# Twelve tiles per ranked unit, four buffers for stage and gathered rows, and dot products that begin in the first table

### Which function is being tuned?

```python
q = (xt @ w_pq).reshape(t, PK_HEADS, 2, PK_DQ // 2)
scores = jnp.einsum('thpc,hpnc->thpn', q, sub_keys)
s1, i1 = lax.top_k(scores[:, :, 0], PK_TOPK)
s2, i2 = lax.top_k(scores[:, :, 1], PK_TOPK)
...                                   # 256 sums of pairs, the best 16 of them
gates = jax.nn.softmax(top_s, axis=-1)
pre = jnp.einsum('tkd,td->tk', expert_u[i_blk], x_blk)
act = jax.nn.gelu(pre, approximate=False) * g_blk
out = jnp.einsum('tk,tkd->td', act, expert_v[i_blk])
```

### What does the change do?

A unit of ranking holds 12 tiles instead of 8, with a tile in more of the pauses of the ranking; the first two units are ranked among the last 16 tiles of the query projection. The stage has four buffers, and each is filled two tiles ahead. Gathered rows have four slots from the fifth step of v's rows on, two of them in a part of the activations that the second half of the second table now reads first (`SECOND_ORDER`). The dot products begin 22 tiles before the end of the first table and stop at tile 118 of the second; the weighted sums go from tile 132 to 252 instead of 136 to 250. Cut to its core:

```diff
-UNIT_TILES = 8
+UNIT_TILES = 12
 WEIGH_UNITS = 2
 WEIGHINGS = TB * PK_HEADS // WEIGH_UNITS
 GATE_TILES = 4
 WEIGH_TILES = WEIGH_UNITS * UNIT_TILES + GATE_TILES
 WEIGH_ROUNDS = WEIGH_TILES // 4
+LAST_WEIGH = WEIGH_TILES * (WEIGHINGS - 1) + GATE_TILES
...
+SECOND_ORDER = ((0, 4, 4), (4, 8, -4), (8, G_BLOCKS, 0))
...
+AHEAD = 2
+FEW_SLOTS = 4
+FEW_PAIRS = 8
...
+        stages = [stage[:, 0, 0:2 * MANY], stage[:, 1, 0:2 * MANY], act_pair[:, 0, 0:2 * MANY], act_pair[:, 1, 0:2 * MANY]]
...
+        def few_slot(n, q):
+            m = 2 * (n - FEW_STEPS) + q
+            if m < FEW_PAIRS:
+                return q, n + 1
+            m -= FEW_PAIRS
+            return m % FEW_SLOTS, m // FEW_SLOTS + 1 + (FEW_STEPS + FEW_PAIRS // 2 if m % FEW_SLOTS < 2 else 0)
...
+        few_sum = x_few
+        few_slots = [few_rows[:, 0:TILE], few_rows[:, TILE:D], region(4608, TILE), region(4608 + TILE, TILE)]
+        v_cols = [small[:, 0:8 * MANY].rearrange("p (b t) -> p b t", b=8), region(CHUNKS * MANY - 2048, 8, MANY)]
...
+            def stage_chunk(v, r, c, first=False):
+                if not first:
+                    hold(act, "act", lo_used, T_V + v - 3)
+                act.activation(stages[c][:, 0:MANY].unsqueeze(1), experts[:, ds(4 * r + c, 1), :],
+                               ACT.Copy).then_inc(stage_hi_ready, 1)
+            def value_round(half, i, here, following, first=False):
                 for c in range(4):
                     v = CHUNKS * half + 4 * i + c
-                    if not (first and c < 2):
-                        hold(act, "act", lo_used, T_V + v - 1)
-                    act.activation(stage[:, c % 2:c % 2 + 1, 0:MANY], experts[:, ds(4 * i + c, 1), :],
-                                   ACT.Copy).then_inc(stage_hi_ready, 1)
                     round_tile(act, T_V + v, c % RAW, c % SPLIT, T_V // RAW + CHUNKS // RAW * half + i)
                     if first and c < 2:
                         gelu_chunk(CHUNKS - 2 + c, c)
-            value_round(0, 0, first=True)
-            with act.Fori(1, CHUNKS // 4) as i:
-                value_round(0, i)
-            FEW_GELU_ROUND = 1
-            with act.Fori(0, FEW_GELU_ROUND) as i:
-                value_round(1, i)
+                    if c < 4 - AHEAD:
+                        stage_chunk(v + AHEAD, here, c + AHEAD)
+                    elif following is not None:
+                        if half == 0 and c == 4 - AHEAD and i is not G_BLOCKS - 1:
+                            hold(act, "act", gated, i + 2)
+                        stage_chunk(v + AHEAD, following, c + AHEAD - 4)
...
+                    tile(0)
...
+                    for n, _ in enumerate(sixteen([key_in[:, k] for k in range(2)], [key_work[:, k] for k in range(2)],
+                                                  [key_top[:, k] for k in range(2)], [key_index[:, k] for k in range(2)])):
+                        tile(1 + n)
+                    tile(3)
...
+            def query_tile(u, k):
+                n = PQ_CHUNKS + UNIT_TILES * 2 // 3 * u + 2 * (k // 3) + k % 3
+                if k % 3 < 2:
+                    rest_tile(dve, *tile_at(T_PQ, 0, 4, n)[:3])
+                    if n % 2 == 1:
+                        take_query(n // 2 - 1, (n // 2 - 1) % 2)
+            dve.wait_ge(scores_ready, TB)
+            for u in range(WEIGH_UNITS):
+                choose(u, lambda k: query_tile(u, k))
+            rest_tile(dve, *tile_at(T_U, 0, 4, 0)[:3])
+            take_query(PQ_CHUNKS - 1, 1)
+            weigh(0)
+            dve.wait_ge(scores_ready, 8)
+            for w in range(1, WEIGHINGS):
+                with dve.Fori(0, WEIGH_UNITS) as u:
+                    choose(WEIGH_UNITS * w + u, lambda k: expert_tile(w, u, k))
                 weigh(w)
...
-            FEW_CHUNK = CHUNKS - 8
-            plain(WEIGHINGS * WEIGH_TILES // 2, FEW_CHUNK)
+            FEW_CHUNK = CHUNKS - 16
+            plain(LAST_WEIGH // 2, FEW_CHUNK)
...
+                slot, landed = few_slot(n, q)
+                rows_in = few_slots[slot]
+                dve.wait_ge(few_landed[slot], 16 * landed)
...
-            FEW_U_FROM, FEW_U_TO, FEW_V_FROM, FEW_V_TO = 2, 127, 136, 250
+            FEW_U_FROM, FEW_U_TO, FEW_V_FROM, FEW_V_TO = -22, 118, 132, 252
...
+            for i in range(FEW_CHUNK // 2 + 2, CHUNKS // 2):
+                for k in range(4):
+                    rest_tile(dve, *tile_at(T_U, i, 4, k)[:3])
+                    if k % 2 == 1:
+                        take_pre(2 * i + (k - 3) // 2, (k - 3) // 2 % 2)
+                    few_work(4 * i + k - 2 * CHUNKS)
...
+            def stage_rest(v):
+                p, c = v % CHUNKS // 4, v % 4
+                r = p if v < CHUNKS else p + next(moved for start, stop, moved in SECOND_ORDER if start <= p < stop)
+                dve.wait_ge(stage_hi_ready, v + 1)
+                dve.tensor_tensor(stages[c][:, MANY:2 * MANY].unsqueeze(1), experts[:, ds(4 * r + c, 1), :],
+                                  stages[c][:, 0:MANY].unsqueeze(1).bitcast(F32), ALU.subtract).then_inc(stage_lo_ready, 1)
             def value_tile(half, i, c):
                 v = CHUNKS * half + 4 * i + c
-                dve.wait_ge(stage_hi_ready, v + 1)
-                dve.tensor_tensor(stage[:, c % 2:c % 2 + 1, MANY:2 * MANY], experts[:, ds(4 * i + c, 1), :],
-                                  stage[:, c % 2:c % 2 + 1, 0:MANY].bitcast(F32), ALU.subtract).then_inc(stage_lo_ready, 1)
                 rest_tile(dve, T_V + v, c % RAW, c % SPLIT)
+                if v + AHEAD < 2 * CHUNKS:
+                    stage_rest(v + AHEAD)
...
+                    slot, _ = few_slot(n, q)
+                    m = 2 * (n - FEW_STEPS) + q
+                    if m >= FEW_PAIRS + FEW_SLOTS:
+                        pool.wait_ge(few_done, 2 * n + q - FEW_SLOTS + 1)
+                    elif m >= FEW_PAIRS + 2:
+                        pool.wait_ge(stage_lo_ready, CHUNKS + 14)
+                    elif n >= 1:
                         pool.wait_ge(few_done, 2 * n + q - 1)
-                    pool.indirect_dma_start(few_rows[:, q * TILE:(q + 1) * TILE], None,
-                                            table.rearrange("e (h f) -> (e h) f", h=2),
+                    pool.indirect_dma_start(few_slots[slot], None, table.rearrange("e (h f) -> (e h) f", h=2),
                                             bass.IndirectOffsetOnAxis(ap=few_index[:, q, r:r + 1], axis=0)
-                                            ).then_inc(few_landed[q], 16)
+                                            ).then_inc(few_landed[slot], 16)
...
```

More of the change, by code:

```diff
@@ L171, in build @@
         ids = small[:, 0:2 * P].bitcast(U32).rearrange("p (q u r) -> p q u r", q=2, u=PK_HEADS)
-        few_sum = small
+        stages = [stage[:, 0, 0:2 * MANY], stage[:, 1, 0:2 * MANY], act_pair[:, 0, 0:2 * MANY], act_pair[:, 1, 0:2 * MANY]]
         def region(start, *shape):
@@ L443, in build @@
         scores_quad = region(28672, 4, 2, TB, 2 * P)
[L444 to L450, removed]
+        key_in, key_work = region(26624, 2, P), region(26880, 2, P)
+        cand, cand_work = region(27136, TOPK, TOPK), region(27392, TOPK * TOPK)
+        picked = region(27648, 2, TOPK, TOPK)
+        key_top, key_index = region(28160, 2, TOPK), region(28192, 2, TOPK).bitcast(U32)
+        key_index_f = region(28224, 2, TOPK)
+        best, best_index = region(28256, TOPK), region(28272, TOPK).bitcast(U32)
+        best_index_f, ranks_f = region(28288, TOPK), region(28320, 2, TOPK)
         best_all = region(22528, 16, TOPK)
@@ L480, in build @@
                                                         sem("few_read"))
-        few_rows_in, x_few_ready, few_landed = sem("few_rows_in"), sem("x_few_ready"), [sem(f"few_landed{b}") for b in range(2)]
+        few_rows_in, x_few_ready, few_landed = sem("few_rows_in"), sem("x_few_ready"), [sem(f"few_landed{b}") for b in range(FEW_SLOTS)]
         few_done, few_pre, few_gelu = sem("few_done"), sem("few_pre"), sem("few_gelu")
@@ L574, in _, with value_block @@
             v_tiles = v_table.rearrange("(p c) (h f) -> h c p f", c=CHUNKS, h=2)
-            def value_block(j, half=0):
+            def value_block(j, half=0, moved=0):
                 for k in range(RAW):
                     n, slot, _, _ = tile_at(T_V + CHUNKS * half, j, RAW, k)
-                    load_tile(sp, n, slot, v_tiles[half][ds(j * RAW + k, 1)].rearrange("a p f -> (a p) f"))
+                    load_tile(sp, n, slot, v_tiles[half][ds((j + moved) * RAW + k, 1)].rearrange("a p f -> (a p) f"))
             for tb in range(TB):
@@ L592, in _ @@
                 value_block(G_BLOCKS - 2 + buf)
-            with sp.Fori(0, G_BLOCKS) as m:
-                value_block(m, half=1)
+            for start, stop, moved in SECOND_ORDER:
+                with sp.Fori(start, stop) as m:
+                    value_block(m, half=1, moved=moved)
             stream(T_PLE, w_ple, 0, 1)
@@ L812, in _ @@
             for w in range(WEIGHINGS):
```

(107 more changed lines are left out.)

21 lines of the change are left out of this document (9 added, 12 removed).

### What does the profiler show before the change?

How to read it: one execution, slowest core, us unless ns; L and a number is a source line. 1 busy time by engine, 2 the same in 40 slices (tenths; PEclk the granted TensorE clock), 3 DMA queues, 4 the chain that set the end, 5 groups by cost and what they waited for, 6 DMA issues and landing times.

```text
span 2222.1 us, 38375 instructions
## 1 busy us (share of the span) xinstructions
PE 2093.5 (94%) x12266; PEld 1886.0 (85%) x12266; DVE 1651.4 (74%) x2501; ACT 1066.5 (48%) x1445; POOL 751.5 (34%) x423
## 2 busy tenths in 40 slices
PE   7999999979999999999999999999999998898997
PEld 7888878978888888888899899989898988888875
DVE  6885777965557888888865567888888777777755
ACT  6543665234445444444444444545454444444454
POOL 0121000000000788888888821223322233333000
PEclk9999997999999999999999999999999999999998
DMA  5754558035555777777787767999998788888554
GB/s 193 254 187 160 189 180 313 1 137 194 180 171 170 186 191 187 191 190 189 189 211 210 217 208 266 334 335 342 335 331 304 253 283 284 305 293 283 171 175 138
DMA packets 171859, 496.19 MB, mean 223 GB/s; under 512 B 48625, under 2 KB 49041, under 8 KB 169873
## 3 DMA queue, kind: packets, MB, share of 16 engines
q1 hardware_dynamic: 117056, 413.39, 57.0%
q0 software_dynamic: 51200, 67.25, 11.0%
q10 hardware_dynamic: 3536, 14.78, 1.9%
HBM read 476.31 MB, written 19.04 MB: 223 GB/s over the span
## 4 chain that ended last, share of the span: by engine, by line
PE 60%; DVE 14%; DMA 11%; DVEq 6%; issue 5%; ACT 4%; ACTq 0%; SPq 0%
PE ps L249 18%; PE ps L254 10%; PE ps L1826 8%; DMA arena<-in_v_table,few_index 7%; PE ps L275 5%; PE ps L269 5%; PE ps L270 5%; DVE lo L229 4%; PE ps L1831 4%; DMA arena<-in_u_table,few_index 3%; ACT hi L223 3%; DVEq L1280 2%; DVE gate_in_sb L1397 1%; DVE arena L1392 1%; PE ps L351 1%
## 5 line engine op out<-in xcount | busy, mean ns | idle before, releaser
L229 DVE TENSOR_TENSOR lo<-raw,hi 128x1024 fp32r<-128x1024 f32 x724 | 891.3, 1235 | 357.8 <-ACT hi L223 318.2
L223 ACT ACTIVATE hi<-raw 128x1024 fp32r<-128x1024 f32 x724 | 762.7, 1055 | 620.6 <-PE ps L249 359.8
L249 PE MATMUL ps<-act_pair,hi 128*128 128x448 f32 (+1 forms) x2816 | 657.5, 376 | 11.7 <-issue 5.9
L1569 POOL DMA_INDIRECT gate_map<-gate_in_sb x256 | 486.9, 1902 | 434.2 <-DVEq L1356 356.5
L249 PEld LDWEIGHTS ps<-act_pair,hi 128*128 128x128 f32 x2816 | 506.3, 190 | 63.0 <-ACT hi L223 7.4
L1826 PE MATMUL ps<-stage,hi 128*128 128x448 f32 x2048 | 474.0, 374 | 42.5 <-DVE stage L1431 41.1
L1826 PEld LDWEIGHTS ps<-stage,hi 128*128 128x128 f32 x2048 | 371.0, 191 | 78.5 <-DVE stage L1431 50.2
L254 PEld LDWEIGHTS ps<-act_pair,lo 128*128 128x128 f32 x2816 | 365.9, 191 | 58.7 <-DVE lo L229 46.2
L254 PE MATMUL ps<-act_pair,lo 128*128 128x224 f32 (+1 forms) x2816 | 384.7, 279 | 16.3 <-DVE lo L229 14.7
L1831 PEld LDWEIGHTS ps<-stage,lo 128*128 128x128 f32 x2048 | 272.7, 194 | 7.2
L1831 PE MATMUL ps<-stage,lo 128*128 128x224 f32 x2048 | 272.1, 276 | 0.0
(11 more groups left out here) (244 smaller groups left out, 1306.6 us busy)
## 6 DMA issues: line engine op xcount, KB each, us to landing
raw<-in_expert_u SPq DMA_DIRECT2D x256, 512.0 KB
raw<-in_v_table SPq DMA_DIRECT2D x256, 512.0 KB
raw<-in_w_in_cols SPq DMA_DIRECT2D x64, 512.0 KB
raw<-in_w_in_rows SPq DMA_DIRECT2D x48, 512.0 KB
raw<-in_w_out SPq DMA_DIRECT2D x32, 512.0 KB
raw<-in_w_pq SPq DMA_DIRECT2D x32, 512.0 KB
raw<-in_w_gate SPq DMA_DIRECT2D x32, 512.0 KB
gate_map<-stage SPq DMA_DIRECT2D x1, 14336.0 KB, 41.2
```

The lines of the kernel that those rows point to most:

```text
L223: act.activation(hi[:, use, :], raw[:, slot, :], ACT.Copy).then_inc(hi_ready, 1)
L229: dve.tensor_tensor(lo[:, use, :], raw[:, slot, :], hi[:, use, :].bitcast(F32), ALU.subtract).then_inc(lo_ready, 1)
L249: mm = pe.matmul(first_tokens(out_ap), hi[:, use, d8 * P:(d8 + 1) * P], first_tokens(act_pair[:, d, :]), start=(d == 0), stop=False)
L1569: pool.indirect_dma_start(gate_map, bass.IndirectOffsetOnAxis(ap=place[0:n, unit, r:r + 1], axis=0), gates_out[0:n, unit, r:r + 1], None, ...
```

### How fast was the old version?

| what | before |
|---|---|
| median of 3 runs, us | 2223.75 (2223.36 to 2226.78) |
| the profiled execution: its own time, its span, us | 2223.96, 2222.1 |
| TensorE busy with matmuls | 2093.5 us, 94% |
| VectorE busy | 1651.4 us, 74% |
| ScalarE busy | 1066.5 us, 48% |
| GpSimd busy | 751.5 us, 34% |
| mean granted TensorE clock | 0.978 |
| bytes moved | 496.19 MB, mean 223 GB/s |

### What happened to the run time?

The edit saved 4.5% of the run time.

| | before | after |
|---|---|---|
| median, us | 2224.19 (2223.36 to 2226.78, 4 runs) | 2125.29 (2124.42 to 2125.95, 4 runs) |
| ratio to before | 1 | 0.9553, 95% interval 0.9537 to 0.957 |
| profiled span, us | 2222.1 | 2123.1 |
| TensorE busy | 2093.5 us, 94% | 2050.7 us, 97% |
| mean granted clock | 0.978 | 0.984 |

What follows compares the result with a forecast made beforehand. TensorE was taken to bound both expert tables, with VectorE close behind. Gains and losses of 40 - 5 + 27 + 15 = 77 us led to a forecast of 2148 us, range 2120 to 2184.

Steps and rivals of the forecast that it cites:

- The first table: Ranking in the first table: twelve tiles per unit spread each weighing over 28 tiles instead of 20, gaining 40 us.
- The query projection: Query stage: the first weighing moves here, its second half gets two units in 16 tiles, losing some 5 us.
- The second half of the second table: There, four slots for rows and four stages filled two tiles ahead take both waits off the path, gaining 27 us.
- The first half: Second table, first half: dot products every 2.19 tiles instead of 1.95 give the two-slot gather time, gaining 15 us.
- The scatter in time: Scatter of the gates: begun near 680 us, it ends near 1255, before the first dot product at about 1270.
- The feared stop of VectorE: At the first dot product: scatter past 1320 us stops VectorE 50 us or more, toward 2235 us; slower 0.04.
- the drops that were feared from denser work: Granted clock, in the same slower case: denser work brings further drops that eat every gain, for 2235 us; slower 0.04.

### Why was the prediction right, and where its sizes were off?

**The main cause.** The largest part of the 98.9 us is the first table, which went from 697.9 to 656.2 us because VectorE's ranking was cut into shorter pieces between more tiles. With eight tiles per unit put back at the old places, and everything else as changed, the first table took 694.4 us and the kernel 2162.88 instead of 2125.29 us. The second part, almost as large, is the second half of the second table (40.1 us), and 24.8 us of that is the gather's loop through two slots.

**The first table: 40 us forecast, 41.7 us measured.** The argument was that a tile needs 2.52 us where nothing intrudes, that the stage lost 55 us (52, since its start was read one tile too early), that VectorE's work between two tiles outlasts the two split buffers, and that a weighing's load of 60 to 67 us fits under 28 tiles (70.6 us). The trace after shows 2.52 us from tile to tile right through the ranking, and the run with eight tiles brought the 55.4 us per weighing back, where 20 tiles make 50.5. The load came out a little below the estimate: from 850 to 1100 us, inside the ranking, VectorE was busy for 84% of the time after, or 59.3 us per weighing. Before it was busy for 86%, or 47.9 us per weighing, which is under the 50.5 us of 20 tiles. So the sum of VectorE's busy time was not what was too large; the chain of waits leaves TensorE at single stretches of VectorE's work and of its sequencer's waits between two tiles, as the forecast said. Right in mechanism and in size; whether more tiles or their places did it is not separated.

**The query projection: 5 us of loss forecast, none measured.** From its first tile to the first tile of the first table it was 94.78 us in both traces (577.53 to 672.31 and 581.37 to 676.15). A tile of that stage costs 2.79 us of TensorE, and two units' work spread over sixteen of them stayed under it.

**The second half of the second table: 27 us forecast, 40.1 us measured.** This is the step that failed in size. "I count 27 us" was a fraction of the waits that the profile named: 48.2 us of VectorE for rows, 29.3 us of TensorE for staged remainders. The runs showed another sum. The gather with two slots is a loop of transfer (about 8.7 us), weighted sum (1.28 us) and issue (about 0.3 us), about 10.1 us for two halves on average. So the 64 halves take 323 us, and the tiles in which no sums are taken come on top at 2.51 us each. The traces before and after split the same way: it was 32.8 and 21.6 us up to the third sum, 316.9 and 292.1 us from there to the last sum, and 20.0 and 15.9 us from the last sum on. So 24.8 us came from the loop and 15.3 us from the six tiles that now lie inside the stretch of the sums. Putting two slots back cost 19.4 us; with them, taking the sums from tile 136 to 250 as before cost 16.2 us more; two stage buffers cost 6.8 us alone. The three make 42.4 us against the 40.1 us that the change gained, though no run undid all three at once. The two waits were also not two separate losses. VectorE works in program order, so a late row held the next staged remainder as well, as the chain of waits before shows:

```profile
1779.05 8.96 DMA arena<-in_v_table,few_index
...
1789.24 0.40 DVE stage L1431
...
1789.68 2.74 PE ps L1826 x8
```

With two slots and four stage buffers TensorE still waited 14.6 us, now for the tiles' `lo`. The four added tiles before and two after looked like bookkeeping in the diff, and I gave them no price. They have that price beside two slots; beside four it wasn't tried. The granted clock over this half was 0.97 before and 0.99 after; what of the gain is the clock's alone is not separated.

**The first half: 15 us forecast, 18.5 us measured, for a reason that was half right.** I gave it all to the wider spacing of the dot products. With the dot products back inside the second table only 6.5 us returned, and with two stage buffers 8.3 us (5.6 in a run that had two slots for v's rows besides): the gates and a dot product after each other kept VectorE from the next staged chunk for 3.3 us, longer than a tile. The two make 12 to 15 us; the remaining 4 to 6 us are open, since no run undid both, and none put the gates back behind the tile, from where the change moved them.

**The scatter in time: right.** It was to run from about 680 to 1255 us, ahead of the first dot product at about 1270. It ran from 686.6 to about 1252, and the dot product came at 1274.8. The feared stop of VectorE did not come (it waited 7.9 us for rows of u in all), and the granted clock rose from 0.978 to 0.984 in the mean, against the drops that were feared from denser work.

**Sum.** 40 - 5 + 27 + 15 made 77 us; measured by the same stages it is 41.7 + 0 + 40.1 + 18.5 = 100.3 us, with 3.8 us lost before the first table and 2.5 us gained behind the second, which no term covered. Every term came out at or above its forecast, so the errors added up instead of cancelling, and the measured 2125.29 us lies near the low end of the range, 2120 us. Why the stretch ahead of the query takes 2 to 4 us longer in the changed kernel and in all of its variants (674.4 to 676.0 us against 672.1 to the first table) stays open.

### What carries over to other kernels?

Where a gather's buffers are refilled only when they have been read, work out the loop first (transfer plus use plus issue, divided by the buffers) and compare its total with the stretch that the program leaves for it: here the loop was longer, the time outside of that stretch came on top in full, and six more tiles of stretch were worth 16.2 us where two more slots were worth 19.4. And where an engine in program order does odd work between tiles, look for the longest run between two deliveries and not only at its mean load: from 850 to 1100 us VectorE was busy for 86% of the time before and for 84% after, while TensorE's busy time rose from 239.4 to 250.0 us, and shorter pieces between more tiles gave back 38 us in the whole table.

### What did the runs show of the hardware?

A gather of 128 half rows, 512 KB, landed 8.2 us after its issue in the median with the table streaming beside it (5.1 at least, 11.7 at most; changed kernel). The Trainium skill, "DMA: Bandwidth & Descriptors", section "Anatomy of one DMA — SWDGE (gpsimd) path", fits a transfer issued by GpSimd as about 2.0 us plus its bytes at 436 GB/s, which by estimate would be 3.2 us here. The trace disagrees under this load, and the measurement decides: the DMA engines were busy for 0.88 to 0.93 of these stretches, and no run here has the gather without that load.

ScalarE issued 17 small and middling transfers one after the other, and no tile was rounded meanwhile. Its timeline after, first and last of them:

```profile
1217.41 0.62 ACTq L854 DMA_DIRECT2D few_index<-few_ids  x1
...
1226.56 0.45 ACTq L858 DMA_DIRECT2D arena<-in_norm_ffn  x1
1227.35 2.00 ACT L236 ACTIVATE hi<-raw 128x1024 fp32r<-128x1024 f32 x2 [8.94 <-issue]
```

And the windows around it, with busy time and count of PE, PEld, DVE, ACT and POOL, then granted clock, DMA share and GB/s:

```profile
1220.00:1230.00 10.00, 4.50 (x24) 4.06 (x24) 1.47 (x2) 2.29 (x3) 8.17 (x7) 0.77 0.98 236
1230.00:1240.00 10.00, 10.00 (x58) 9.40 (x58) 5.69 (x6) 3.74 (x5) 8.78 (x5) 0.88 0.81 249
```

TensorE ran dry for 5.5 us, the granted clock was 0.77 and 0.88 in these windows, and the next eight matmuls took 3.35 us instead of 1.64: the lower of the two levels, 1.2 instead of 2.4 GHz, for that group. The Trainium skill, "TensorE: Matmul & The Clock Gate", section "Part 1: The HAM clock gate (the "warmup" mystery)", states that the clock falls to half when the engine goes idle; the trace agrees, with 3.35 against 1.64 us. The kernel before has the same stop at 1221 us (its next eight matmuls: 3.35 us), so it costs both nearly alike.
